# Decoder trunk layer on 8 cores: squares of x moved ahead of a's copies, scale weights loaded by row halves, shift weights requested earlier

### What is the reference?

```python
def layer(x, c, prefix, pos0, ...):
    mod = silu(c) @ w_ada + b_ada
    shift, scale, gate = split(mod, 3)
    h = rmsnorm(x, norm_gain) * (1.0 + scale[:, None]) + shift[:, None]
    z = h @ w_in                                    # a, ga, u, v, gb, ma, mb
    ya, new_pool = pool_mixer(a, prefix, pos0, ...)
    ya = ya * silu(ga)
    yb, new_v = spatial_gate(u, v, ...)             # gelu, layernorm, lower-triangular W_s per chunk of 128
    yb = yb * silu(gb)
    merged = sigmoid(ma) * (ya @ w_branch_a) + sigmoid(mb) * (yb @ w_branch_b)
    return x + gate[:, None] * (merged @ w_out), new_pool, new_v   # one final rmsnorm follows
```

### What does the change do?

The order of the a stage is written out. Scale weights are loaded as rows 0 to 511 and rows 512 to 1023 of all 1024 columns, instead of as two column halves of all rows, and both modulation stages wait for both. The squares of x stand up to two tiles further ahead; the root and xn of tiles 8 and 9 stand ahead of block 1's copies to hT, those of 12 and 13 ahead of block 2's; the request for shift0, shift1 and v stands behind tile 9's root and xn and block 1's copies in the list; the cast wa_s moves from block 0 to behind tile 15's root. T2 now stands after (a, 1, 1) and T3 after (a, 0, 2). The first four v tiles do their first four of eight matmuls as one stage.

```diff
-    w_from = {"scale0": w_ada_v[:, :, D:D + 512], "scale1": w_ada_v[:, :, D + 512:2 * D],
+    w_from = {"scale0": w_ada_v[:, 0:4, D:2 * D], "scale1": w_ada_v[:, 4:8, D:2 * D],
...
-    for b in range(4):
-        if b < 3:
-            n = 4 * b + 4
-            order += [("X", n), ("X", n + 1), ("root", n, n + 2), ("xn", n), ("xn", n + 1), ("a", 0, b), ("X", n + 2), ("a", 1, b),
-                      ("X", n + 3), ("root", n + 2, n + 4), ("xn", n + 2), ("xn", n + 3), ("a", 2, b)]
-            order += [("a", 3, 0), ("T", 1), ("E", 1), ("wa", "s")] if b == 0 else [("T", b + 1), ("E", b + 1), ("a", 3, b)]
-            order += [("W", "shift0"), ("W", "shift1"), ("W", "v")] if b == 1 else []
-        else:
-            order += [("a", g, b) for g in range(4)]
+    def pair(t):
+        return [("root", t, t + 2), ("xn", t), ("xn", t + 1)]
+
+    order += [("X", 4), ("X", 5)] + pair(4)
+    order += [("a", 0, 0), ("X", 6), ("a", 1, 0), ("X", 7)] + pair(6)
+    order += [("a", 2, 0), ("X", 8), ("a", 3, 0), ("X", 9), ("T", 1)] + pair(8) + [("E", 1)]
+    order += [("W", "shift0"), ("W", "shift1"), ("W", "v")]
+    order += [("X", 10), ("X", 11)] + pair(10)
+    order += [("a", 0, 1), ("X", 12), ("a", 1, 1), ("X", 13)] + pair(12) + [("T", 2), ("E", 2)]
+    order += [("a", 2, 1), ("X", 14), ("a", 3, 1), ("X", 15)] + pair(14) + [("wa", "s")]
+    order += [("a", 0, 2), ("T", 3), ("E", 3), ("a", 1, 2), ("a", 2, 2), ("a", 3, 2)]
+    order += [("a", g, 3) for g in range(4)]
     order += [("mod", "shift", 0), ("mod", "shift", 1), ("R", 0), ("R", "s"), ("R", 1), ("a", "s"), ("R", 2), ("R", 3)]
     for b in range(4):
...
+        order += [("v", 0, 3)] if b == 0 else []
         for t in range(4 * b, 4 * b + 4):
...
-                wait_weights(f"{which}{half}")
+                wait_weights("scale0" if which == "scale" else f"shift{half}")
+                wait_weights("scale1" if which == "scale" else f"shift{half}")
                 for n in range(4):
                     for k in range(8):
-                        ins = e.matmul(bk[:, n * NC_MOD:(n + 1) * NC_MOD], slot_of[f"{which}{half}"][:, k, n * 128:(n + 1) * 128],
-                                       cT[:, k, 0:NC_MOD], start=k == 0, stop=k == 7)
+                        if which == "scale":
+                            w = slot_of[f"scale{k // 4}"][:, k % 4, (4 * half + n) * 128:(4 * half + n + 1) * 128]
+                        else:
+                            w = slot_of[f"shift{half}"][:, k, n * 128:(n + 1) * 128]
+                        ins = e.matmul(bk[:, n * NC_MOD:(n + 1) * NC_MOD], w, cT[:, k, 0:NC_MOD], start=k == 0, stop=k == 7)
...
+            elif stage == "v" and len(at_) == 2:
+
+                for t in range(at_[0], at_[1] + 1):
+                    bk = bank(("v", t), "vg", t)
+                    wait_h(0)
+                    pe.wait_ge(s("d_v_low"), 16)
+                    for k in range(4):
+                        e.matmul(bk[:, :], hT[:, k, columns(t)], slot_of["v"][:, k, :], start=k == 0, stop=False)
...
-                bk = bank(("v", t), "vg", t)
-                for k in range(8):
+                wait_weights("v")
+                bk = bank_of["v", t] if t < 4 else bank(("v", t), "vg", t)
+                for k in range(4 if t < 4 else 0, 8):
```

More of the change, by code:

```diff
@@ L153, in emit @@
             slot_of[name] = sb("w_" + name, [128, 2, 4, 512], BF16, at_)
+        elif name[:-1] == "scale":
+            slot_of[name] = sb("w_" + name, [128, 4, D], BF16, at_)
         else:
@@ L246, in emit @@
         w_from[name] = w_in_v[:, :, col:col + 512]
-    w_last = {"scale0": ("mod", "scale", 0), "scale1": ("mod", "scale", 1), "shift0": ("mod", "shift", 0),
+    w_last = {"scale0": ("mod", "scale", 1), "scale1": ("mod", "scale", 1), "shift0": ("mod", "shift", 0),
               "shift1": ("mod", "shift", 1), "a": ("a", 3, 3), "v": ("v", SAMPLE), "u": ("u", 3, 4), "gb": ("gb", 3, 4), "ga": ("ga", 3, 4),
@@ L320, in emit @@
     m_order = [k[1:] for k in order if k[0] == "merge"]
-    v_order = [k[1] for k in order if k[0] == "v"]
+    v_order = [k[1] for k in order if k[0] == "v" and len(k) == 2]
     s_order = [k[1:] for k in order if k[0] == "sgu" and k[1] != "s"]
@@ L350, in wait_weights @@
             if name == "v":
-                pe.wait_ge(s("d_v_low"), 16)
+                pe.wait_ge(s(f"d_{name}_low"), 16)
             pe.wait_ge(s("d_" + name), at("d_" + name, 1))
@@ L420, in pe_program @@
                 P = rows[t]
-                wait_weights("v")
                 if t < SAMPLE:
@@ L572, in act_program @@
                 e.activation(apool[:, g, NS + b * 512:NS + (b + 1) * 512], bk[:, :], AF.Copy).then_inc(s("a"), up("a", (g, b)))
-            elif stage == "v":
+            elif stage == "v" and len(at_) == 1:
                 t = at_[0]
@@ L897, in pool_program @@
                 elif name == "v":
-                    e.dma_start(out=slot_of[name][:, 0:4, :], in_=w_from[name][:, 0:4, :]).then_inc(s("d_v_low"), up("d_v_low", 1, 16))
-                    e.dma_start(out=slot_of[name][:, 4:8, :], in_=w_from[name][:, 4:8, :]).then_inc(s("d_v"), up("d_v", 1, 16))
+                    low = f"d_{name}_low"
+                    e.dma_start(out=slot_of[name][:, 0:4, :], in_=w_from[name][:, 0:4, :]).then_inc(s(low), up(low, 1, 16))
+                    e.dma_start(out=slot_of[name][:, 4:8, :], in_=w_from[name][:, 4:8, :]).then_inc(s("d_" + name), up("d_" + name, 1, 16))
                 else:
```

### Where does the old version spend its time?

How to read it: one execution, slowest core, us unless ns; L and a number is a source line. 1 busy time by engine, 2 the same in 40 slices (tenths; PEclk the granted TensorE clock), 3 DMA queues, 4 the chain that set the end, 5 groups by cost and what they waited for, 6 DMA issues and landing times.

```text
span 463.2 us, 7208 instructions; the slowest of 8 cores (458.8 to 463.2 us)
## 1 busy us (share of the span) xinstructions
PE 408.7 (88%) x2402; PEld 217.0 (47%) x2402; DVE 251.9 (54%) x409; ACT 145.2 (31%) x266; POOL 123.3 (27%) x161
## 2 busy tenths in 40 slices
PE   0307688799999999899999999999999999999992
PEld 0203344444555565455555555555445555544441
DVE  0412734378858899798322322233335738357965
ACT  0515335673233423333322222222112222223421
POOL 1400531016440075700032212241112223121421
PEclk9999889989999999999999999999999999999997
DMA  8999339766989806060006000019910040395344
GB/s 177 242 268 314 115 40 151 137 178 88 154 135 160 132 1 92 0 93 0 2 12 93 1 1 1 0 16 145 216 80 0 1 183 1 58 343 241 143 170 194
DMA packets 29077, 50.72 MB, mean 110 GB/s; under 512 B 1528, under 2 KB 20464, under 8 KB 29025
## 3 DMA queue, kind: packets, MB, share of 16 engines
q0 software_dynamic: 18768, 18.88, 29.6%
q1 hardware_dynamic: 10273, 31.39, 20.2%
HBM read 60.32 MB, written 9.27 MB: 150 GB/s over the span
## 4 chain that ended last, share of the span: by engine, by line
PE 67%; DVE 12%; DMA 8%; issue 7%; ACT 4%; POOL 1%; DVEq 0%; POOLq 0%; ACTq 0%
PE pbk L364 34%; PE pbk L525 12%; DMA w_scale<-w_ada 8%; PE pbk L489 6%; PE pbk L494 6%; PE pbk L415 5%; DVE pt L632 4%; DVE st L751 3%; ACT hT L565 2%; DVE xn L675 2%; ACT xn L552 1%; DVE s_mid L797 1%; PE pbk L501 1%; PE pbk L516 1%; DVE mv L753 1%
## 5 line engine op out<-in xcount | busy, mean ns | idle before, releaser
L933 POOL TENSOR_TENSOR mergedT<-sma,smb 128x412 bf16<-128x412 bf16 (+1 forms) x40 | 40.7, 1018 | 160.8 <-DVE smb L824 160.8
L821 DVE TENSOR_TENSOR sma<-pbk,sma 128x412 bf16<-128x412 f32 (+1 forms) x40 | 23.5, 587 | 100.2 <-PE pbk L489 100.2
L364 PE MATMUL pbk<-hT,w_ma 128*128 128x412 bf16 (+1 forms) x320 | 62.4, 338 | 0.0
L364 PE MATMUL pbk<-hT,w_mb 128*128 128x412 bf16 (+1 forms) x320 | 62.4, 337 | 0.0
L525 PE MATMUL pbk<-w_out,mergedT 128*128 128x512 bf16 x256 | 55.4, 379 | 0.0
L613 ACT ACTIVATE sma<-pbk 128x412 bf16<-128x412 f32 (+1 forms) x40 | 20.6, 515 | 99.9 <-PE pbk L364 99.9
L364 PEld LDWEIGHTS pbk<-hT,w_ma 128*128 128x128 bf16 x320 | 31.0, 98 | 25.8 <-issue 1.6
L364 PEld LDWEIGHTS pbk<-hT,w_mb 128*128 128x128 bf16 x320 | 31.2, 97 | 24.7
L525 PEld LDWEIGHTS pbk<-w_out,mergedT 128*128 128x128 bf16 x256 | 25.0, 98 | 30.1
L415 PE MATMUL pbk<-hT,w_a 128*128 128x512 bf16 x128 | 33.8, 430 | 0.9 <-DVE hT L714 0.9
L489 PE MATMUL pbk<-sga,w_bab 128*128 128x412 bf16 (+1 forms) x160 | 34.5, 338 | 0.0
(11 more groups left out here) (137 smaller groups left out, 522.7 us busy)
## 6 DMA issues: line engine op xcount, KB each, us to landing
xin<-xp SPq DMA_DIRECT2D x8, 512.0 KB, 17.8
xhi<-xp SPq DMA_DIRECT2D x8, 512.0 KB, 21.6
w_f<-w_out SPq DMA_DIRECT2D x2, 2048.0 KB, 11.8
xlo<-xp SPq DMA_DIRECT2D x8, 512.0 KB, 10.6
yp<-xhi SPq DMA_DIRECT2D x8, 512.0 KB, 3.0
yp<-xlo SPq DMA_DIRECT2D x8, 512.0 KB, 2.6
w_scale<-w_ada POOLq DMA_DIRECT2D x2, 1024.0 KB, 28.5
wa_f<-w_in SPq DMA_DIRECT2D x2, 1024.0 KB, 21.8
```

The source lines that it names most:

```text
L364: ins = e.matmul(bk[:, 0:c1 - c0], w[:, k, j * 128:(j + 1) * 128], hT[:, k, c0:c1], start=k == 0, stop=k == 7)
L821: e.tensor_tensor(sma[n % 3][:, 0:w], bk[:, 0:w], sma[n % 3][:, 0:w], ALU.mult).then_inc(s("t1"), up("t1", (i, p)))
L933: e.tensor_tensor(mergedT[:, i, c0:c1], sma[n][:, 0:c1 - c0], smb[n][:, 0:c1 - c0], ALU.add).then_inc(s("merged"), up("merged", (i, p)))
```

### What were the times without the change?

| | |
|---|---|
| median of 3 runs | 466.41 us (465.38 to 466.57) |
| profiled execution | 464.9 us, span 463.2 us, cores 458.8 to 463.2 us |
| busy | PE 88%, PEld 47%, DVE 54%, ACT 31%, POOL 27% |
| chain that ended last | PE 67%, DVE 12%, DMA 8%, issue 7%, ACT 4% |
| its DMA part | w_scale<-w_ada, 8% |
| DMA queues | q0 (software) 18768 packets, 18.88 MB; q1 (hardware) 10273 packets, 31.39 MB |
| issue to landing | w_scale 28.5 us, wa_f 21.8 us, xin 17.8 us, xhi 21.6 us (medians) |

### What did the forecast say?

The prediction took TensorE to bound the kernel from about 39 us on; 9 us from the earlier start plus 1 us in the a stage made 10 us off 466.4, so 456.5 us, range 451 to 462.5.

### What happened to the run time?

Change in run time: -0.5%.

The changed kernel took 463.3 us (median of 8, 462.71 to 464.35), the kernel before 465.89 us in the same comparison; the ratio is 0.995, 95% interval 0.9934 to 0.9966, a gain of some 2.3 us. A few disturbed runs are left out of the ratios.

What follows compares the result with a forecast made beforehand.

Steps and rivals of the forecast that it cites:

- 8 to 9 us off the path: At the head, the a stage starts near 30 us instead of 39, with scale weights complete at 26 to 28 us.
- About 1 us gained: In the a stage, blocks 2 and 3 lose waits of 2.2 and 1.6 us; with the other moves, about 1 us gained.
- The split of v moves little: At the first four v tiles, doing their matmuls in two parts was claimed to change the time little; no size given.
- TensorE bounds the kernel from 39 us on: Whole kernel from about 39 us on: TensorE sets the time, so what counts is when its unbroken work starts.
- The stall of the third transpose beside the cast: Late in the a stage, the moved cast stretches tiles 14 and 15 and holds T3 some 3 to 5 us.
- Shift requested earlier: In the DMA queues, the early shift request shares with tiles 10 to 15, which are needed late enough; no size given.

### Why the forecast of 456.5 us was wrong

**The main cause.** Of the gain of 10 us that was forecast (9 from an earlier start, 1 in the a stage, nothing lost to the split of v), 2.3 us were left when VectorE began its statistics of v, and 2.3 us is what the kernel gained (0.995 of the time before, 463.3 us). By the medians of the cores the start brought 5.8 us instead of 9, the a stage lost 1.8 us instead of gaining 1, and the split of the first four v tiles took 1.7 us. Most of the miss (6 of 7.7 us) is thus in the sizes of the start and of the a stage.

That the new layout of the scale weights brings the gain and the split takes a part back is shown by changing one at a time. With the scale weights by row halves and nothing else the kernel took 0.9905 of the time before (a gain of 4.4 us), the whole change 0.995 (2.3 us), and the whole change with v tiles 0 to 3 undivided 0.9895 (4.9 us). The split makes TensorE do 16 matmuls for four tiles and then 4 more before v tile 0 is ready, instead of 8. ScalarE, whose 1.28 us table load and first gelu stand behind that tile, waited 0.95 to 1.9 us for it, and VectorE's first statistics came 14.0 us after the last a matmul instead of 12.3. The size of the split's cost in the time is less sure: 2.6 us when it was taken out of the changed kernel, 0.6 us when it was added to the row halves alone, where the intervals with it (0.9888 to 0.9945) and without it (0.9881 to 0.9928) overlap. In the traces it lengthens the way from the last a matmul to the first v statistics by 1.8 us in the one case and by 1.5 us in the other.

**"8 to 9 us off the path" at the start** is the step that failed by most: right in mechanism, wrong in size. The two queues again moved almost equal counts of packets (338 and 341), the larger packet took 0.204 us, forecast 0.2, and the last scale weights landed at 29.4 us instead of 36.9 (medians), forecast 26 to 28. But the first a matmul came at 32.0 instead of 37.8 us, a gain of 5.8 (31.1 to 31.4 us in the profiles of the five other kernels with this layout). Three things are behind the rest. The 39 us that the forecast starts from is one core's; the median of the cores was 37.8. Before, half of the modulation was done by 24.3 us, and the first a matmul came 1.0 us after the last landing; with row halves all of the modulation and the scaling of a's weights stand behind it, 2.6 us. And the forecast had the second half of a's weights land at 28 to 30 us, from a median of 21.8 us that lies between two halves of 18.9 and 24.7 us: that half landed at 31.4 us on this core already before. With its queue getting less (3.37 instead of 4.27 MB in the first 28 us) it landed at 33.7 us (median), and held the slowest core until 34.67 us.

**"About 1 us gained" in the a stage** was a loss of 1.8 us (49.5 instead of 47.7). The new order is not much to blame: at the old start it took 48.0 us, and the old order at the new start 49.3. The early start meets weights and tiles that have not landed: VectorE waited 0.7 to 1.9 us on the eight cores for the second half of a's weights to land, where it had not waited for it before, and on the slowest core ScalarE's squares stood 0.59 and 0.33 us for tiles of x. The new order only moves the waits: block 1 started after one wait of 3.70 us for hT, where before there were three that add up to much the same, and the wait beside the cast went from the first transpose after block 0 to the third, that of tiles 12 to 15.

**"The split of v moves little"** failed too: on TensorE it adds no work, but on the chain ScalarE, VectorE, GpSimd it moves the start by 1.7 us. Behind it lies the premise **"TensorE bounds the kernel from 39 us on"**. TensorE is busy there, but from v on the path runs through VectorE's line of work and one store. From VectorE's first v statistics to the first merge matmul it was 122.3 to 123.4 us (medians of the cores) in seven of the eight kernels measured, whatever TensorE did between: the u stage took 29.8 to 33.1 us. Inside this stretch two pieces are fixed. From the first v statistics to the last write of v's sample rows it was 34.1 to 34.2 us on every core of the seven. Then VectorE, 3.0 to 6.9 us idle, waited until the store of those rows had landed, 4.6 to 7.8 us after its issue. From there, VectorE's first pool sum, to the first merge matmul it was 81.4 to 83.2 us on all 64 cores. Which engine leads inside these 82 us was not separated; VectorE was idle for 9 to 11 of them.

When VectorE's tail (Bs, the prefix sums and a's last rows) was put ahead of the last two v tiles, TensorE's wait of 2.2 us and its slow clock (0.77 from 131.7 to 139 us) went and the u stage fell from 33.1 to 30.0 us. Yet the kernel took 0.9991 of the time before, 1.9 us more than the changed one: the store came 2 us later, behind the tail, and TensorE waited for VectorE afterwards. From the first merge matmul to the last output matmul it is 232.0 to 232.1 us in all eight.

**The stall of the third transpose beside the cast**, forecast 3 to 5 us, was there (2.56 + 1.69 us), but as a cost that the kernel before has too, in its first transpose. It is worth more than its waits: with the cast held until tile 15 was normalised, the a stage was 4.9 us shorter and the kernel took 0.9846 of the time before. On the slowest cores TensorE's waits gave 3.2 of that (4.25 against 1.03), and the rest came from the matmuls behind them, 0.22 us each at a granted clock of 1.00 instead of 0.26 at 0.83.

**Shift requested earlier**: no wait for it shows on the path, as forecast; it was not tried by itself.

### What carries over to other kernels?

An engine that is 88% busy need not be the path. Compare the distance between two milestones over several variants; where it stays fixed while the busy engine's stages vary, the path is elsewhere, and what releases each piece of it says where (here a store that nobody had in mind: leaving out or moving that wait was not tried). A regrouping that is free for the busy engine can delay the first item of the chain behind it; look at who waits for the first item, not at the sum. Before a large read is hurried, look at what lands next and at what work then stands behind the landing: the wait passes to that, and the other queue gets less. A median over two transfers is not the landing of the second, and one core is not the median of eight.

### What did the runs show that was not expected?

- Two normalisations of 128x1024 on VectorE took 4.57 us beside GpSimd's two casts of 4.18 us, and 1.42 us when the casts started behind them, which then took 3.72 us. The order alone was worth 4.8 us of the kernel. The Trainium skill (SBUF — State Buffer, "Who interferes with whom") has it that VectorE in a 2-port mode and GpSimd hold a shared port pair for a whole instruction, and that the one that comes second is blocked. The trace agrees with the blocking and does not show the mode: the first cast, begun 0.16 us ahead, took 1.89 us as it does alone, the normalisation beside it 2.28 us instead of 0.75, and the second cast 2.35 us.
- A wait of 2.2 us of TensorE was followed by a granted clock of 0.77 for 7.3 us and matmuls that took 1.7 us longer (17.21 instead of 15.53 for 88), where after 0.55 us no drop showed. With v tiles 0 to 3 undivided the wait was 0 to 1.1 us and the u stage 29.9 us, but the statistics came earlier too; with the tail put ahead wait and slow clock were gone and the kernel was slower. So neither shows as time of the kernel by itself.
- A 4 KB read in the scale weights' queue took 0.204 us a packet where the 2 KB read of the kernel before took 0.11: DMA time by itself hardly fell (the page has 18768 - 17744 = 1024 packets fewer, so 1024 x 0.204 = 209 against 2048 x 0.11 = 225 us of engine time). From 20 to 26 us its queue had 71.8% of the engines at equal counts of packets (338 and 341), where the 2 KB reads had 55.6% (491 and 492); the earlier landing fits half as many turns.
